# Squares of a retention head summed on VectorE before TensorE averages them, and the last head's statistics one output tile earlier

## The chip, the cores and the metric

One Trainium2 chip; the same program runs on 8 of its cores, each with its own 130 tokens of the sequence to deliver. There is no exchange between cores. The metric is the device time of the slowest core, in microseconds (us).

## The reference, cut to what matters

Two layers over 1024 tokens of width 1024. The first layer is a retention layer with 4 heads; each head gives 512 values per token, which are normalized over the head, multiplied by a gate and projected back.

```python
mu = jnp.mean(o, axis=-1, keepdims=True)
var = jnp.mean(jnp.square(o - mu), axis=-1, keepdims=True)
o = ((o - mu) * lax.rsqrt(var + NORM_EPS)).reshape(B, S, H * dv)
return (jax.nn.silu(g) * o) @ w_out
```

Around it stand adaLN modulation and RMS norms (x goes on as x + gate * rmsnorm(y)), a gated feed-forward layer with a short convolution, and a second layer with sliding-window attention. The change touches only the four lines above.

## The kernel before

Everything is held with features on the 128 partitions and tokens along the free dimension: a core works on a window of W = 260 tokens (130 own, the rest before them). A weight tile is 128x1024 float32 (512 KB). Products keep float32 precision by splitting: ScalarE copies the raw tile into the upper half (`w_hi`, L882), then VectorE (L1253) or, for every fourth tile, GpSimd (L1720) subtracts to get the rest, and TensorE makes three products for each pair (L422 to L424): 24 matmuls with 260 columns make one tile. Three split tiles exist at a time.

SyncE streams the raw pieces from HBM into 5 places in the stage of interest; a piece is only issued when the piece that last held its place was used, and the pieces are issued strictly in order. Between the weights stand "units", 512 KB pieces of modulation weights that VectorE alone reduces (L1236, and a small addition L1242 after every eighth). So one output tile brings two pieces, a unit and a weight.

The order of work on each engine is the order in which the code is written: an instruction that waits holds up all that stands behind it on its engine. Two stages matter:

- **Value stage** (weights 40 to 55, four tiles per head). For head h the values come out of TensorE, VectorE completes them into `ret_out` (L1501). TensorE averages them (`head_mean`, L627: 4 matmuls), VectorE subtracts the mean (`center`, L1474), ScalarE squares (`center_square`, L1020, into `ret_sq`, four tiles of 260 columns), TensorE sums the squares into columns (`head_variance`, L461), VectorE adds epsilon (L1274), GpSimd takes the root (L1710), VectorE makes a diagonal of it (`deviation`, L1279), TensorE spreads it (`root_spread`, L454), VectorE multiplies by it and by the gate (`normal`, L1482 and L1486), and `gated_hi` (ScalarE, L1024) and `gated_lo` (VectorE, L1490) split the result into `gated`, the input of the output products. These steps of a head are laid into the tiles of the next heads.
- **Output stage** (weights 56 to 71, tiles i = 0 to 15). The steps of the last head, number 3, are laid into tiles 0 to 4. Tile 6 is the first that needs head 3, so TensorE waits there for its `gated_lo` (semaphore `r_lo`).

GpSimd's own order in these stages is: root of head 2, split of weight 59, root of head 3, split of weight 63. ScalarE issues a transfer of the bias table (780 KB, L1093) at tile 6.

The small column sums, in the code:

```python
def mean_columns(squares, tiles, to):
    for j in range(squares.shape[2] // QB):
        for i, k in enumerate(tiles):
            last = pe.matmul(to[0:QB, j:j + 1], squares[:, k, QB * j:QB * j + QB], mean_d[:, 0:1],
                             start=(i == 0), stop=(i == len(tiles) - 1))
```

Of the kernel before, what the change touches and what calls it, by code (L numbers as in the profile page):

```python
# [21 lines left out]
ALU = mybir.AluOpType  # L22
# [7 lines left out]
RH = 4  # L30
# [142 lines left out]
COLUMNS = 384  # L173


def trunk(nc, x_d, xt_d, c_d, cols_d, stream_d, sinks_d, rel_d, hot_d, tab_d, ktab_d, qtab_d, pos_d, kmask_d, out):
# [5 lines left out]
    with ctx:  # L182
# [29 lines left out]
        def view(name, base, at, size, dt=F32):  # L212
            return put(name, size, dt, at=base + 4 * at)[0]
# [31 lines left out]
        o_sq = view("ret_sq", s_at, 14776, 4 * W).rearrange("p (t c) -> p t c", t=4)  # L245
# [44 lines left out]
        def bank(b, n=1):  # L290
            return ps[:, 512 * b:512 * (b + n)]
# [8 lines left out]
        def sem(name):  # L300
            return ctx.enter_context(nc.semaphore(name))
# [18 lines left out]
        ms_row_out, ms_turned, ms_ready = sem("ms_row_out"), sem("ms_turned"), sem("ms_ready")  # L320
# [7 lines left out]
        gs_in = sem("gs_in")  # L328
        o_out, mu_done, o_cent, o_sqd = (sem(n) for n in ("o_out", "mu_done", "o_cent", "o_sqd"))
        o_norm, r_mul, r_hi, r_lo = (sem(n) for n in ("o_norm", "r_mul", "r_hi", "r_lo"))  # L330
        xw_in, gate_ready, y_done, y_out = sem("xw_in"), sem("gate_ready"), sem("y_done"), sem("y_out")
        x_new, x_sq = sem("x_new"), sem("x_sq")
        h_tmp, h_hi, h_lo = sem("h_tmp"), sem("h_hi"), sem("h_lo")
# [81 lines left out]
        def _(pe):  # L415
            def w_ready(n):
                used(pe, PLACE[n])
                return (w_r[:, n % NW, 0, :].rearrange("p (k f) -> p k f", k=KT),
                        w_r[:, n % NW, 1, :].rearrange("p (k f) -> p k f", k=KT))

            def three(o, wh, wl, xh, xl, first, last):
                pe.matmul(o, wh, xh, start=first, stop=False)  # L422
                pe.matmul(o, wh, xl, start=False, stop=False)  # L423
                return pe.matmul(o, wl, xh, start=False, stop=last)  # L424
# [32 lines left out]
# [6 lines that stand above are left out]
                return last  # L463
# [29 lines left out]
            for n in range(N_Q, N_G):  # L493
                h, t = (n - N_Q) // 2, (n - N_Q) % 2
# [127 lines left out]
            def head_mean(h):  # L622
                pe.wait_ge(o_out, 4 * h + 4)
                if h > 0:
                    pe.wait_ge(o_cent, h)
                for t in range(4):
                    last = pe.matmul(bank(6)[:, 0:W], mean_d, o_sb[:, h % 3, t, :], start=(t == 0), stop=(t == 3))  # L627
                last.then_inc(mu_done, 1)

            def head_variance(h):  # L630
                pe.wait_ge(o_sqd, h + 1)
                if h > 0:
                    pe.wait_ge(o_norm, h)
                mean_columns(o_sq, range(4), bank(7)[:, COLUMNS:]).then_inc(ms_turned, 1)


            pe.wait_ge(a_lo, RH * KT)
# [47 lines left out]


            pe.wait_ge(o_out, 4 * RH)
            for i, (d, part) in enumerate(OUT_ORDER):
                n = N_OUT + i
                wh, wl = w_ready(n)  # L690
                if part == 0 and d >= 6:
                    pe.wait_ge(y_out, d - 5)
                if i == 0:
                    pe.wait_ge(r_lo, 2)
                if i == 6:
                    pe.wait_ge(r_lo, RH)
                for j in range(KT):
                    f = KT * part + j
                    last = three(bank(OUT_BANK[d])[:, 0:W], wh[:, j, :], wl[:, j, :], G[:, f, 0:W], G[:, f, W:2 * W],
                                 f == 0, f == 15)  # L700
                last.then_inc(w_done, 1)
                if i == 0:
                    root_spread(W, W // QB, bank(7))
                    head_mean(RH - 1)
                if i == 2:
                    head_variance(RH - 1)
                if i == 3:
                    root_spread(W, W // QB, bank(7))
                if 11 <= i:
                    y_squares(0, i - 11)  # L710
                    if i == 15:
                        for done in (5, 6):
                            y_squares(0, done)
# [157 lines left out]
        def _(act):  # L871
# [144 lines left out]
            def center_square(h):  # L1016
                act.wait_ge(o_cent, h + 1)
                if h > 0:
                    act.wait_ge(ms_turned, ROOT_HEADS + h)
                act.activation(o_sq, o_sb[:, h % 3], ACT.Square).then_inc(o_sqd, 1)  # L1020

            def gated_hi(h):
                act.wait_ge(r_mul, h + 1)
                act.activation(G[:, 4 * h:4 * h + 4, 0:W], o_sb[:, h % 3], ACT.Copy).then_inc(r_hi, 1)  # L1024
# [59 lines left out]
            act.wait_ge(w_done, N_OUT)  # L1084
            act.dma_start(xw, x_d[:, :, PRIOR:S]).then_inc(xw_in, 16)
            for i, (d, part) in enumerate(OUT_ORDER):
                if i == 1:
                    gated_hi(RH - 2)
                    center_square(RH - 1)
                if i == 4:  # L1090
                    gated_hi(RH - 1)
                if i == 6:
                    act.dma_start(bias[0:QB], bias_rows).then_inc(bias_in, 16)  # L1093
                    act.dma_start(kmask[0:QB], kmask_d).then_inc(kmask_in, 16)
                feed(N_OUT + i + 2)
                if part == 1:
                    y_take(0, d)
# [120 lines left out]
        def _(v):  # L1218
# [7 lines left out]
            def link(ins):  # L1226
                v.wait_ge(vector_own, mark(ins))
# [17 lines left out]
            def feed(n):  # L1245

                while fed[0] <= min(n, N_W - 1):
                    m = fed[0]
                    if not N_XT <= m < N_V:
                        units(sum(UNITS_BEFORE.get(i, 0) for i in range(m + 1)) - united[0])  # L1250
                    if m not in ON_POOL:
                        v.wait_ge(w_hi, m + 1)
                        v.tensor_tensor(w_r[:, m % NW, 1, :], landed(v, PLACE[m]),  # L1253
                                        w_r[:, m % NW, 0, :].bitcast(F32), ALU.subtract).then_inc(raw_used, 1)
                    fed[0] += 1
# [216 lines left out]
            def center(h):  # L1472
                v.wait_ge(mu_done, h + 1)
                v.scalar_tensor_tensor(o_sb[:, h % 3], along(bank(6)[:, 0:W], 4), -D / DV, o_sb[:, h % 3], ALU.mult,  # L1474
                                       ALU.add).then_inc(o_cent, 1)

            def deviation(h):
                root_diagonal(W, W // QB, bank(7)[:, COLUMNS:COLUMNS + W // QB], scale=D / DV)

# [8 lines left out]
            def gated_lo(h):  # L1488
                v.wait_ge(r_hi, h + 1)
                v.tensor_tensor(G[:, 4 * h:4 * h + 4, W:2 * W], o_sb[:, h % 3], G[:, 4 * h:4 * h + 4, 0:W].bitcast(F32),  # L1490
                                ALU.subtract).then_inc(r_lo, 1)

            for h in range(RH):
                for t in range(4):
                    n = N_V + 4 * h + t
                    feed(n + 2)
                    v.wait_ge(w_done, n + 1)
                    if n == N_V:
                        v.wait_ge(sigma_out, RH)
                    b = bank((4 * h + t) % 6)  # L1500
                    v.scalar_tensor_tensor(o_sb[:, h % 3, t, :], sigma[:, h, :], b[:, 0:1], b[:, 0:W], ALU.mult,  # L1501
                                           ALU.add).then_inc(o_out, 1)
                    if h > 0 and t == 0:
                        center(h - 1)
                    if h > 1 and t == 0:
                        normal(h - 2)
                    if h > 1 and t == 1:
                        gated_lo(h - 2)
                    if h > 0 and t == 3:
                        deviation(h - 1)  # L1510

# [65 lines left out]

            gate(0)
            for i in range(16):
                feed(N_OUT + i + 2)  # L1580
                if i == 0:
                    center(RH - 1)
                    normal(RH - 2)
                if i == 1:
                    gated_lo(RH - 2)
                if i == 2:
                    deviation(RH - 1)
                if i == 3:
                    normal(RH - 1)
                if i == 4:  # L1590
                    gated_lo(RH - 1)
# [316 lines left out]
```

## Time and profile before

| what | value |
|---|---|
| time, median of 3 runs | 1019.15 us (1017.01 to 1019.72) |
| time of the profiled execution | 1020.02 us |
| span of its slowest core (core 1) | 1018.2 us; the other cores 1005.9 to 1016.6 us |
| TensorE busy | 909.4 us, 89% |
| VectorE busy | 705.1 us, 69% |
| ScalarE, GpSimd busy | 442.2 us, 171.8 us |
| value stage | ends at 439 us on core 1 |
| output stage | 439 to 504 us on core 1 |

The span runs from a core's first to its last instruction; the time is 1.8 us more. Times of rows are microseconds from the span's start. All rows below are of core 1, the slowest. A matmul of float32 shows as two records where it is split, so 16 column sums are x32. A matmul's record is longer than its share of the engine: the next starts 0.12 us later at full clock, 0.22 us later at half clock.

### The profile page before, as it was taken

Reading aid. Unit: us, or ns where it says so; the run is one execution under the profiler, and the core shown is the slowest. Engines: PE = TensorE matmul, PEld = TensorE weight load, DVE = VectorE, ACT = ScalarE, POOL = GpSimd, SP = SyncE. Lnnn points to the kernel's source line nnn. Section 1 sums busy time; section 2 is a strip of 40 time slices with the busy share of each in tenths; the row PEclk is TensorE's granted clock in tenths of the full one; section 3 lists DMA queues with packets and bytes.
Section 4 is the critical chain, followed back from the end, with each engine's and each line's share of the span. In section 5 each row is a group of like instructions: output and inputs, shape, how many; then the busy total and the mean of one; then the engine's idle time right before and its main releaser. Section 6 shows DMA issues by size and latency. Waiting matters only on the chain.

```text
span 1018.2 us, 16496 instructions; the slowest of 8 cores (1005.9 to 1018.2 us)
## 1 busy us (share of the span) xinstructions
PE 909.4 (89%) x6616; PEld 837.0 (82%) x6616; DVE 705.1 (69%) x1092; ACT 442.2 (43%) x797; POOL 171.8 (17%) x144
## 2 busy tenths in 40 slices
PE   2189789999999989997999999999997879999896
PEld 1078788888899989987979999999786447999896
DVE  2665465877668778876667776788578625899853
ACT  1144352222313223323446666534355534898762
POOL 0000000000000001210245445411000000255422
PEclk9579899999999999889999999999998559999999
DMA  8886763333378799669916666699525004578670
GB/s 224 243 273 168 204 189 106 104 103 104 100 222 269 231 299 292 209 215 268 327 48 188 186 185 182 195 301 333 195 83 163 21 5 160 168 264 261 229 238 22
DMA packets 58915, 192.88 MB, mean 189 GB/s; under 512 B 6101, under 2 KB 13655, under 8 KB 58583
## 3 DMA queue, kind: packets, MB, share of 16 engines
q1 hardware_dynamic: 48384, 176.18, 54.1%
q10 hardware_dynamic: 10455, 15.65, 6.1%
q8 instruction: 52, 0.85, 0.3%
q14 instruction: 24, 0.20, 0.1%
HBM read 188.08 MB, written 3.73 MB: 188 GB/s over the span
## 4 chain that ended last, share of the span: by engine, by line
PE 45%; DVE 23%; DMA 17%; issue 6%; ACT 6%; POOL 2%; ACTq 1%; SPq 0%; DVEq 0%; POOLq 0%
DMA raw<-in_stream 17%; PE ps L422 11%; PE ps L423 10%; PE ps L424 10%; DVE w_split L1253 8%; DVE raw L1236 4%; ACT w_split L882 3%; PE ps L428 3%; PE ps L429 2%; PE ps L661 2%; PE ps L838 2%; PE ps L461 2%; PE ps L781 1%; POOL w_split L1720 1%; DVE conv L1599 1%
## 5 line engine op out<-in xcount | busy, mean ns | idle before, releaser
L1253 DVE TENSOR_TENSOR w_split<-raw,w_split 128x1024 fp32r<-128x1024 f32 x194 | 248.4, 1285 | 99.6 <-ACT w_split L882 98.9
L882 ACT ACTIVATE w_split<-raw 128x1024 fp32r<-128x1024 f32 x224 | 234.9, 1053 | 158.8 <-DMA raw<-in_stream 113.3
L1236 DVE SCALAR_TENSOR_TENSOR raw<-raw,c_row 128x1024 f32<-128x1024 f32 x112 | 153.5, 1380 | 41.6 <-DMA raw<-in_stream 41.1
L422 PE MATMUL ps<-tokens,w_split 128*128 128x260 f32 (+1 forms) x448 | 148.5, 331 | 33.3 <-DVE w_split L1253 28.6
L423 PE MATMUL ps<-tokens,w_split 128*128 128x260 f32 (+1 forms) x448 | 145.6, 325 | 0.0
L424 PE MATMUL ps<-tokens,w_split 128*128 128x260 f32 (+1 forms) x448 | 145.3, 324 | 0.0
L1720 POOL TENSOR_TENSOR w_split<-raw,w_split 128x1024 fp32r<-128x1024 f32 x30 | 72.5, 2418 | 425.5 <-ACT w_split L882 425.4
L422 PEld LDWEIGHTS ps<-tokens,w_split 128*128 128x128 f32 x448 | 89.0, 199 | 42.3 <-DVE w_split L1253 30.8
L422 PE MATMUL ps<-h_layer,w_split 128*128 128x260 f32 x384 | 109.8, 286 | 1.8 <-POOL h_layer L1739 0.9
L423 PE MATMUL ps<-h_layer,w_split 128*128 128x260 f32 x384 | 108.5, 283 | 0.0
L424 PE MATMUL ps<-h_layer,w_split 128*128 128x260 f32 x384 | 108.5, 283 | 0.0
L423 PEld LDWEIGHTS ps<-tokens,w_split 128*128 128x128 f32 x448 | 89.0, 199 | 5.8
L424 PEld LDWEIGHTS ps<-tokens,w_split 128*128 128x128 f32 x448 | 88.8, 198 | 5.6
L428 PE MATMUL ps<-h_layer,w_split 128*128 128x260 f32 x352 | 88.2, 292 | 0.9 <-DVE w_split L1253 0.9
L429 PE MATMUL ps<-h_layer,w_split 128*128 128x260 f32 x352 | 86.6, 283 | 0.0
L422 PE MATMUL ps<-scores,w_split 128*128 128x260 f32 (+1 forms) x256 | 72.8, 284 | 5.5 <-DVE w_split L1253 5.5
L422 PEld LDWEIGHTS ps<-h_layer,w_split 128*128 128x128 f32 x384 | 72.3, 188 | 3.7 <-issue 1.9
L424 PE MATMUL ps<-scores,w_split 128*128 128x260 f32 (+1 forms) x256 | 72.3, 282 | 0.0
L424 PEld LDWEIGHTS ps<-h_layer,w_split 128*128 128x128 f32 x384 | 72.3, 188 | 0.0
L423 PE MATMUL ps<-scores,w_split 128*128 128x260 f32 (+1 forms) x256 | 72.2, 282 | 0.0
L423 PEld LDWEIGHTS ps<-h_layer,w_split 128*128 128x128 f32 x384 | 72.2, 188 | 0.0
L428 PEld LDWEIGHTS ps<-h_layer,w_split 128*128 128x128 f32 x352 | 66.3, 188 | 2.0 <-DVE w_split L1253 1.4
(202 smaller groups left out, 2003.1 us busy)
## 6 DMA issues: line engine op xcount, KB each, us to landing
raw<-in_stream SPq DMA_DIRECT2D x328, 512.0 KB, 5.1
raw<-in_xt SPq DMA_DIRECT2D x8, 512.0 KB, 5.8
x_keys<-in_x ACTq DMA_DIRECT2D x2, 1528.0 KB, 10.5
gs_dram<-spare ACTq DMA_DIRECT2D x16, 130.0 KB, 2.7
silu_g<-gs_dram ACTq DMA_DIRECT2D x1, 2080.0 KB, 11.9
x_keys<-in_x ACTq DMA_DIRECT2D x1, 1040.0 KB, 17.1
qtab<-in_qtab ACTq DMA_DIRECT2D x1, 1040.0 KB, 8.9
bias_dram<-bias_row ACTq DMA_DIRECT2D x1, 1040.0 KB, 13.3
```

What stands on the lines that cost most here:

```text
L422: pe.matmul(o, wh, xh, start=first, stop=False)
L423: pe.matmul(o, wh, xl, start=False, stop=False)
L424: return pe.matmul(o, wl, xh, start=False, stop=last)
L428: pe.matmul(o, wh, x, start=first, stop=False)
L429: return pe.matmul(o, wl, x, start=False, stop=last)
L461: last = pe.matmul(to[0:QB, j:j + 1], squares[:, k, QB * j:QB * j + QB], mean_d[:, 0:1], start=(i == 0), stop=(i == len(tiles) - 1))
L661: pe.matmul(bank(5)[:, 0:3 * P], ident, tab[:, 0:3 * P], start=True, stop=True)
L838: last = pe.matmul(bank(4 + b)[HD * half:HD * half + HD, 0:W], vtok[0:rows, j, b, P * t + HD * half:P * t + HD * half + HD], pT[0:rows, g ...
L882: act.activation(w_r[:, m % NW, 0, :], landed(act, PLACE[m]), ACT.Copy).then_inc(w_hi, 1)
L1236: v.scalar_tensor_tensor(r, r, 1.0, c_row, ALU.mult, ALU.mult, accum_out=mods[:, u:u + 1]).then_inc(unit_used, 1)
L1253: v.tensor_tensor(w_r[:, m % NW, 1, :], landed(v, PLACE[m]), w_r[:, m % NW, 0, :].bitcast(F32), ALU.subtract).then_inc(raw_used, 1)
L1720: gp.tensor_tensor(w_r[:, m % NW, 1, :], landed(gp, PLACE[m]), w_r[:, m % NW, 0, :].bitcast(F32), ALU.subtract).then_inc(raw_used_pool, 1)
```

## The change

VectorE adds the four square tiles of a head to one (two additions, in place: 520 columns, then 260), and TensorE takes the columns of that tile alone: 4 matmuls in place of 16. In the value stage the additions stand on VectorE behind `gated_lo` of the head before. In the output stage, `head_mean(3)` moves ahead of tile 0, `head_variance(3)` from behind tile 2 to behind tile 1, and `root_spread` of head 3 from behind tile 3 to behind tile 2. ScalarE's and VectorE's steps of head 3 move ahead with them.

```diff
             def head_variance(h):
-                pe.wait_ge(o_sqd, h + 1)
+                pe.wait_ge(o_added, h + 1)
                 if h > 0:
                     pe.wait_ge(o_norm, h)
-                mean_columns(o_sq, range(4), bank(7)[:, COLUMNS:]).then_inc(ms_turned, 1)
+                mean_columns(o_sq, range(1), bank(7)[:, COLUMNS:]).then_inc(ms_turned, 1)
...
             pe.wait_ge(o_out, 4 * RH)
+            head_mean(RH - 1)
             for i, (d, part) in enumerate(OUT_ORDER):
...
                 if i == 0:
                     root_spread(W, W // QB, bank(7))
-                    head_mean(RH - 1)
+                if i == 1:
+                    head_variance(RH - 1)
                 if i == 2:
-                    head_variance(RH - 1)
-                if i == 3:
                     root_spread(W, W // QB, bank(7))
...
+                if i == 0:
+                    center_square(RH - 1)
                 if i == 1:
                     gated_hi(RH - 2)
-                    center_square(RH - 1)
...
+            def squares_added(h):
+
+                v.wait_ge(o_sqd, h + 1)
+                link(v.tensor_tensor(o_sq[:, 0:2], o_sq[:, 0:2], o_sq[:, 2:4], ALU.add))
+                v.tensor_tensor(o_sq[:, 0], o_sq[:, 0], o_sq[:, 1], ALU.add).then_inc(o_added, 1)
+
...
+                    if h > 0 and t == 1:
+                        squares_added(h - 1)
...
             for i in range(16):
+                if i == 0:
+                    center(RH - 1)
                 feed(N_OUT + i + 2)
                 if i == 0:
-                    center(RH - 1)
+                    squares_added(RH - 1)
                     normal(RH - 2)
                 if i == 1:
                     gated_lo(RH - 2)
+                    deviation(RH - 1)
                 if i == 2:
-                    deviation(RH - 1)
-                if i == 3:
                     normal(RH - 1)
                 if i == 4:
                     gated_lo(RH - 1)
```

VectorE's instructions at the start of the output stage, before the change (the first row is the split of weight 58; `raw` is a unit where `c_row` is read; the `gated` row is head 2's `gated_lo`):

```order
L1253 TENSOR_TENSOR w_split<-raw,w_split 128x1024
L1474 SCALAR_TENSOR_TENSOR ret_out<-ps,ret_out 128x1040
L1482 TENSOR_TENSOR ret_out<-ret_out,ps 128x1040
L1486 TENSOR_TENSOR ret_out<-ret_out,silu_g 128x1040
L1236 SCALAR_TENSOR_TENSOR raw_101,mods<-raw_101,c_row 128x1024
L1490 TENSOR_TENSOR gated<-ret_out,gated 128x4x260
L1236 SCALAR_TENSOR_TENSOR raw,mods<-raw,c_row 128x1024
L1242 TENSOR_TENSOR mods<-mods,cols 128x8
L1253 TENSOR_TENSOR w_split<-raw_102,w_split 128x1024
L1274 TENSOR_SCALAR small<-ps 65x4
L1279 TENSOR_TENSOR ms_diag<-tab,small 65x260
```

The same place on VectorE in the changed program, whose lines are numbered some higher:

```order
L1476 SCALAR_TENSOR_TENSOR ret_out<-ps,ret_out 128x1040
L1255 TENSOR_TENSOR w_split<-raw,w_split 128x1024
L1482 TENSOR_TENSOR ret_sq<-ret_sq 128x520
L1483 TENSOR_TENSOR ret_sq<-ret_sq 128x260
L1490 TENSOR_TENSOR ret_out<-ret_out,ps 128x1040
L1494 TENSOR_TENSOR ret_out<-ret_out,silu_g 128x1040
L1238 SCALAR_TENSOR_TENSOR raw_101,mods<-raw_101,c_row 128x1024
L1498 TENSOR_TENSOR gated<-ret_out,gated 128x4x260
L1276 TENSOR_SCALAR small<-ps 65x4
L1281 TENSOR_TENSOR ms_diag<-tab,small 65x260
L1238 SCALAR_TENSOR_TENSOR raw,mods<-raw,c_row 128x1024
L1244 TENSOR_TENSOR mods<-mods,cols 128x8
```

The pair of small operations for the root (L1274, L1279; now L1276, L1281) stood behind unit 79 and the split of weight 60, and now stands ahead of them.

TensorE where the value stage ends and tile 0 begins, before:

```order
L423 MATMUL ps<-tokens,w_split 128x260
L424 MATMUL ps<-tokens,w_split 128x260
L422 MATMUL ps<-gated,w_split 128x260
L423 MATMUL ps<-gated,w_split 128x260
L424 MATMUL ps<-gated,w_split 128x260
```

And the same place in the changed program:

```order
L424 MATMUL ps<-tokens,w_split 128x260
L425 MATMUL ps<-tokens,w_split 128x260
L628 MATMUL ps<-ret_out,tab 128x260 x4
L423 MATMUL ps<-gated,w_split 128x260
L424 MATMUL ps<-gated,w_split 128x260
```

The four matmuls of head 3's mean, which followed tile 0, now precede it.

## Rows read from the trace of the kernel before

**Rows 1.** The page: the span, and each engine's busy time

```profile
span 1018.2 us, 16496 instructions; the slowest of 8 cores (1005.9 to 1018.2 us)
PE 909.4 (89%) x6616; PEld 837.0 (82%) x6616; DVE 705.1 (69%) x1092; ACT 442.2 (43%) x797; POOL 171.8 (17%) x144
```

**Rows 2.** Windows: busy time of each engine, clock granted, DMA share, GB/s

```profile
440.00:460.00 20.00, 18.34 (x145) 17.61 (x144) 15.91 (x19) 5.28 (x6) 3.80 (x3) 0.91 0.56 190
470.00:472.00 2.00, 2.00 (x11) 2.00 (x10) 1.61 (x3) 0.00 (x0) 0.00 (x0) 0.50 0.83 209
484.00:500.00 16.00, 15.76 (x142) 15.55 (x142) 11.73 (x15) 7.14 (x13) 3.75 (x2) 1.00 0.98 313
```

**Rows 3.** TensorE in order of time, output stage: start, us, what, idle before

```profile
439.07 0.40 PE L422 MATMUL ps<-gated,w_split 128*128 128x260 f32 x1 [0.58 <-DVE ret_out L1501]
453.90 0.39 PE L422 MATMUL ps<-gated,w_split 128*128 128x260 f32 x1 [1.60 <-POOL w_split L1720]
468.33 0.36 PE L422 MATMUL ps<-gated,w_split 128*128 128x260 f32 x1 [3.55 <-DVE gated L1490]
480.60 0.39 PE L422 MATMUL ps<-gated,w_split 128*128 128x260 f32 x1 [1.85 <-DVE w_split L1253]
```

**Rows 4.** The chain that ended last: start, us, what

```profile
442.66 1.77 PE ps L627 x8
...
469.36 8.78 DMA raw<-in_stream
```

**Rows 5.** TensorE in order of time, column sums in the value stage

```profile
412.91 2.42 PE L461 MATMUL ps<-tab,ret_sq 128*65 128x1 f32 x32 [0.55 <-ACT ret_sq L1020]
415.20 0.56 PE L422 MATMUL ps<-tokens,w_split 128*128 128x260 f32 x1
415.56 0.42 PE L423 MATMUL ps<-tokens,w_split 128*128 128x260 f32 x1
431.93 2.05 PE L461 MATMUL ps<-tab,ret_sq 128*65 128x1 f32 x32
433.84 0.36 PE L422 MATMUL ps<-tokens,w_split 128*128 128x260 f32 x1
```

**Rows 6.** VectorE in order of time, both stages

```profile
412.25 1.23 DVE L1490 TENSOR_TENSOR gated<-ret_out,gated 128x1040 fp32r<-128x1040 f32 x1
431.27 1.23 DVE L1490 TENSOR_TENSOR gated<-ret_out,gated 128x1040 fp32r<-128x1040 f32 x1
440.62 1.21 DVE L1253 TENSOR_TENSOR w_split<-raw,w_split 128x1024 fp32r<-128x1024 f32 x1
446.87 1.24 DVE L1486 TENSOR_TENSOR ret_out<-ret_out,silu_g 128x1040 f32<-128x1040 f32 x1
453.90 1.22 DVE L1253 TENSOR_TENSOR w_split<-raw,w_split 128x1024 fp32r<-128x1024 f32 x1
456.31 0.42 DVE L1279 TENSOR_TENSOR ms_diag<-tab,small 65x260 f32<-65x260 f32 x1 [1.12 <-POOL small L1710]
460.34 1.24 DVE L1486 TENSOR_TENSOR ret_out<-ret_out,silu_g 128x1040 f32<-128x1040 f32 x1
464.81 3.38 DVE L1490 TENSOR_TENSOR gated<-ret_out,gated 128x1040 fp32r<-128x1040 f32 x1
```

**Rows 7.** VectorE's short operations, value stage, by line: duration min, median, max

```profile
L1501 DVE SCALAR_TENSOR_TENSOR ret_out<-spare,ps x16: 476/483/491, 377.6 to 438.5; 128x260 f32<-128x260 f32 x16
```

**Rows 8.** GpSimd in order of time, output stage

```profile
451.21 2.63 POOL L1720 TENSOR_TENSOR w_split<-raw,w_split 128x1024 fp32r<-128x1024 f32 x1 [11.05 <-ACT w_split L882]
...
464.66 2.43 POOL L1720 TENSOR_TENSOR w_split<-raw,w_split 128x1024 fp32r<-128x1024 f32 x1 [8.39 <-ACT w_split L882]
```

**Rows 9.** ScalarE in order of time, output stage

```profile
449.13 1.06 ACT L1020 ACTIVATE ret_sq<-ret_out 128x1040 f32<-128x1040 f32 x1
450.09 1.99 ACT L882 ACTIVATE w_split<-raw 128x1024 fp32r<-128x1024 f32 x2
```

**Rows 10.** The transfer issued alone at 449.3: size, us to landing

```profile
raw<-in_stream SPq DMA_DIRECT2D x1, 512.0 KB, 3.7
```

More of the change, by code:

```diff
@@ L330, in trunk @@
         o_norm, r_mul, r_hi, r_lo = (sem(n) for n in ("o_norm", "r_mul", "r_hi", "r_lo"))
+        o_added = sem("o_added")
         xw_in, gate_ready, y_done, y_out = sem("xw_in"), sem("gate_ready"), sem("y_done"), sem("y_out")
```

## The prediction

> **What bounds the kernel now.** I read the page first: TensorE is busy 89% of a span of 1018.2 us, so whatever does not reach TensorE's end of the output stage does not count [rows 1]. Then the windows of the two stages: in the middle (440 to 460 us) TensorE has gaps and the DMA engines are used to 0.56 only, while from 484 to 500 us they are used to 0.98 and carry 313 GB/s; clock granted in between falls to 0.50, which is 1.2 of 2.4 GHz, for short stretches [rows 2]. Then TensorE in order of time: it enters the output stage at 439.07, starts tile 3 at 453.90 after a wait for GpSimd's split of weight 59, waits 3.55 us for head 3's `gated_lo` before tile 6 (468.33), and waits again before tile 9 (480.60), now for the split of a weight that had landed late [rows 3]. The chain of work says why late: a transfer issued at 469.36, when VectorE had freed a place, needed 8.78 us [rows 4]. So the output stage has two bounds in series: VectorE's chain up to tile 6, then the stream of pieces.
>
> **Value stage: the columns and the additions.** TensorE's 16 column sums kept it from 431.93 to 433.84, 1.91 us; four keep it about 0.5 us: 1.4 us less per head. VectorE's two additions I cost from the nearest rows: 260 columns take 0.48 us [rows 7], 1040 columns 1.23 us [rows 6], so 0.96 ns a column more; 520 columns 0.73, and with 0.03 us to hand over between dependent ones 0.73 + 0.03 + 0.48 = 1.24 us. They come behind `gated_lo` of the head before, and there lies the catch. Head 1: `gated_lo` starts 412.25 and leaves VectorE at 413.4; additions until 414.65; columns until 415.2. Before, the columns began at 412.91 and the next tile at 415.20: no change [rows 5, 6]. Head 2: `gated_lo` from 431.27, additions until 433.7, columns until 434.2, against 433.84: +0.35. Head 0 has no `gated_lo` ahead; I take 0 (at best -1.4, TensorE's saving; at worst +0.3). VectorE's later start on what follows adds some 0.15. **Sum of the value stage: +0.5 us**, bounds -1.4 and +1.2 (all three heads as head 2).
>
> **Output stage, on TensorE and VectorE** (times as if it still began at 439.07). The mean takes 1.9 us (as at 442.66 [rows 4] with its hand-over), `center` ends at 442.25, squares 1.06 us until 443.35, and only then, in ScalarE's order, the upper half of weight 58 until 444.4 [rows 9]. VectorE, which split weight 58 at 440.62 before [rows 6], does so until 445.6, adds until 446.8, and ends `normal(2)` at 449.2 (before: 446.87 + 1.24 = 448.1). ScalarE's `gated_hi(2)` and the upper half of weight 59 end at 451.2, as they did, since the squares that stood between them (449.13) are gone [rows 9]. So GpSimd splits weight 59 until 453.9 as before [rows 8]. TensorE: tile 0 until 443.8 (24 matmuls at 0.12 us), spread of head 2, tile 1 until 447.1; the columns wait for `normal(2)`'s first product (448.05) and end 448.55; tile 2 until 451.45.
>
> Now the queue that decides: VectorE has head 3's epsilon done at 451.6, but GpSimd's order has the root **behind** the split of weight 59. The root comes back 1.12 us after 453.9 (as the idle time before 456.31 shows), the diagonal ends at 455.4. VectorE stands still from 451.6 to 455.0, with unit 79 and the split of weight 60 behind that wait. TensorE waits at `root_spread` until 455.45 and starts tile 3 at 455.9: 2.0 us later than 453.90 [rows 3]. On VectorE: unit 79 and its small addition until 456.7 (before 451.7, though that small addition then ran beside GpSimd until 453.9), weight 60 until 457.9 (before 453.90 + 1.22 = 455.1), `normal(3)` until 460.3 (before 460.34 + 1.24 = 461.6: 1.3 earlier), unit 80 and weight 61 until 461.5 and 462.6 (before 457.9 and 459.0), unit 81 463.8, weight 62 464.95 (before 464.9), `gated_lo(3)` until 466.15. Before, `gated_lo(3)` took 3.38 us, because GpSimd's split of weight 63 ran from 464.66 beside it [rows 6, 8]; now weight 63 is issued at 461.5 at the earliest and lands 3.7 us later [rows 10], so the two do not meet. Tile 6 therefore starts about 466.2 against 468.33: **-2.1 us**. TensorE can be there: tiles 3 to 5 end at 464.6 at full clock, 466.3 with one half-clock stretch.
>
> **The stream of pieces.** What freed a place from 454 on, before: 453.9, 454.2, 455.1, 457.9, 459.0, 462.7, 464.9, 469.3; now: 453.9, 456.6, 457.9, 461.5, 462.6, 463.8, 465.0, 467.3. A piece alone lands after 3.7 us [rows 10]; in a busy stretch one follows the other in 0.524 MB / 313 GB/s = 1.67 us [rows 2]. With these two numbers the seventh lands at 468.6 before and 470.2 now, 1.6 us later; with 1.3 us per piece, 0.5 us later. I take 1.1. From there on transfers are due without a break in both kernels, and tile 9 and the later ones wait for them, not for `gated_lo(3)` [rows 3, 4]. So the 2.1 us won at tile 6 turn into a longer wait at tile 9, and the end of the output stage moves by the stream: **+1.1 us** (bounds: -2.1, if tile 6 decides; +2.0, as much as tile 3 is late).
>
> **Sum.** +0.5 + 1.1 = +1.6 us; the feed-forward stage behind is untouched and moves with it. The profiled execution's time was 1020.0 us (span 1018.2), 0.9 above the median of 1019.15; I add the sum to the median: **1020.7 us**.
>
> **Rivals.** (1) *The gain at tile 6 is kept.* If transfers keep up (they have slack on cores that did not wait at tile 9), the stage ends 2.1 - 0.5 = 1.6 us earlier, and if the half-clock stretch that followed the 3.55 us wait (0.50 from 470 to 472 [rows 2]), worth some 1.7 us, goes with the wait, 3.3 us earlier: 1017.5 to 1015.9 us. For it: the slowest core's wait of 1.85 us at tile 9 is the worst case of the stream. Against it: the new still stand of 4 us at `root_spread` can bring such a stretch itself.
> (2) *Slower by the clock.* TensorE's small columns become idle time in the value stage (412.1 to 414.7, 431.9 to 433.7) and 4 us of idle in the output stage. Behind the wait and the columns at 412.91 the matmuls ran with 0.42 us records, at half clock [rows 5]. If two more stretches of that kind come, each worth 1.7 us, the sum is +5.0: 1024.1 us. It decides from the second one on. The Trainium skill (TensorE: Matmul & The Clock Gate, "What's actually happening") says that the throttled clock is the default and activity releases it, so it sides with this rival, in which idle time replaces small matmuls; the rows above show a fall after a stretch that was half small columns already, so the trace does not separate the two.
> (3) *It changes nothing:* additions and removed columns balance, root and stream stay within slack: 1019.2 +- 0.5 us. For it: VectorE was idle for 4.1 of the 20 us from 440 to 460 [rows 2]. Against it: its still stand at the root lies where nothing else can be drawn ahead.
>
> **How the numbers follow.** Forecast 0.48; rival 1 0.19, half of it beyond 3 us; rival 2 0.14; rival 3 0.19. A change under 0.3% (3 us) can hardly be told from none here. Faster by more: 0.10. Slower by more: rival 2 and the upper end of the forecast, 0.17. Within: 0.73. The range leaves out the far half of rival 1 and the far part of rival 2: 1017.2 to 1023.6 us.
>
> **What would show it.** Right: additions of 0.73 and 0.48 us; value stage as long as before; `ms_diag` of head 3 waiting some 3.4 us for GpSimd's root; tile 3 about 2 us later after the stage's start, tile 6 about 2 us earlier, `gated_lo(3)` at 1.2 us instead of 3.38; a longer wait at tile 9. Wrong: tile 9 as early as tile 6 allows (rival 1), more 0.50 stretches (rival 2), or a root that isn't waited for.

## The result, and the profile after

The changed kernel took **1024.14 us** (median of 12 runs, 1021.99 to 1025.91), the kernel before 1018.99 us beside it (median of 12). The ratio is 1.0047, 95% interval 1.0032 to 1.0062: slower by 5 us, where +1.6 us and a range up to 1023.6 were forecast. A second chip gave 1.0032, interval 1.0012 to 1.0052 (the last experiments). In some executions, of either kernel, the cores of one half of the chip show a lower granted clock and the time is longer; the ratios leave these out. The slowest core of the profiled execution is core 5; it ends the value stage at 439.3 us, 1.2 us behind core 1 before, so its rows can be laid beside those ahead of the prediction with that much of a shift.

The page of after, the lines that answer to [rows 1]:

```profile
span 1023.3 us, 16312 instructions; the slowest of 8 cores (1007.8 to 1023.3 us)
PE 907.0 (89%) x6520; PEld 834.6 (82%) x6520; DVE 706.2 (69%) x1100; ACT 441.8 (43%) x797; POOL 172.2 (17%) x144
```

Windows of core 5, columns as in [rows 2]:

```profile
440.00:460.00 20.00, 15.41 (x105) 14.56 (x106) 13.09 (x20) 6.05 (x6) 4.41 (x3) 0.90 0.54 189
458.00:462.00 4.00, 4.00 (x21) 4.00 (x20) 3.96 (x4) 0.65 (x1) 0.00 (x0) 0.50 0.53 202
470.00:472.00 2.00, 2.00 (x19) 2.00 (x18) 2.00 (x1) 1.51 (x3) 1.03 (x1) 1.00 0.97 304
484.00:500.00 16.00, 14.11 (x126) 13.90 (x127) 12.95 (x15) 6.90 (x11) 2.37 (x1) 1.00 0.90 293
```

From 440 to 460 TensorE is busy 15.4 of 20 us, and was 18.3. The half-clock stretch at 470 to 472 [rows 2] is gone from there; another stands at 458 to 462. Wider windows of the two slowest cores, core 1 before, then core 5 after:

```profile
410.00:440.00 30.00, 28.80 (x221) 27.82 (x221) 22.81 (x33) 10.86 (x11) 4.25 (x3) 0.83 0.70 227
460.00:484.00 24.00, 18.61 (x140) 18.21 (x140) 16.37 (x18) 8.28 (x11) 2.43 (x1) 0.93 0.91 260
```

```profile
410.00:440.00 30.00, 25.01 (x168) 24.09 (x166) 25.41 (x36) 10.10 (x10) 3.90 (x3) 0.83 0.60 203
460.00:484.00 24.00, 21.90 (x157) 21.49 (x156) 16.10 (x20) 7.78 (x10) 2.39 (x1) 0.87 0.93 283
```

On these two cores the clock of the value stage is the same, 0.83. The stretch behind 415 us stood there before as well. Over both stages half clock goes from 17.1 us on core 1 to 20.5 on core 5, all of it in the output stage, where one stretch lasts twice as long.

TensorE of core 5 in order of time: value stage, then output stage (start, us, what, idle before):

```profile
415.29 1.04 PE L462 MATMUL ps<-tab,ret_sq 128*65 128x1 f32 x8 [2.76 <-DVE ret_sq L1483]
416.77 0.42 PE L425 MATMUL ps<-tokens,w_split 128*128 128x260 f32 x1
...
421.89 0.28 PE L425 MATMUL ps<-tokens,w_split 128*128 128x260 f32 x1
...
456.35 1.24 PE L455 MATMUL ps<-ms_diag,tab 65*128 65x260 f32 x2 [3.62 <-DVE ms_diag L1281]
457.81 0.42 PE L425 MATMUL ps<-gated,w_split 128*128 128x260 f32 x1
...
462.77 0.28 PE L424 MATMUL ps<-gated,w_split 128*128 128x260 f32 x1
...
479.15 0.39 PE L423 MATMUL ps<-gated,w_split 128*128 128x260 f32 x1 [1.93 <-DVE w_split L1255]
...
485.18 0.39 PE L423 MATMUL ps<-gated,w_split 128*128 128x260 f32 x1 [1.36 <-DVE w_split L1255]
...
489.04 0.39 PE L423 MATMUL ps<-gated,w_split 128*128 128x260 f32 x1 [0.70 <-POOL w_split L1731]
```

Four column sums (x8) in place of sixteen [rows 5], but behind 2.76 us of idle time, and then matmuls with 0.42 us records, that is half clock, until 421.8. The same again in the output stage: 3.62 us of waiting at `root_spread`, and half clock from there to 462.7. Tile 6 has no wait any more (3.55 us before [rows 3]). Tile 9 waits 1.93 us (1.85 before [rows 3]), and now tiles 10 and 11 wait behind it, 1.36 and 0.70 us.

VectorE of core 5 in order of time:

```profile
414.08 0.69 DVE L1482 TENSOR_TENSOR ret_sq<-ret_sq 128x520 f32<-128x520 f32 x1
414.80 0.43 DVE L1483 TENSOR_TENSOR ret_sq<-ret_sq 128x260 f32<-128x260 f32 x1
...
445.55 1.23 DVE L1255 TENSOR_TENSOR w_split<-raw,w_split 128x1024 fp32r<-128x1024 f32 x1 [2.09 <-ACT w_split L883]
446.70 0.69 DVE L1482 TENSOR_TENSOR ret_sq<-ret_sq 128x520 f32<-128x520 f32 x1
...
452.58 0.15 DVE L1276 TENSOR_SCALAR small<-ps 65x4 f32<-65x4 f32 x1
455.87 0.43 DVE L1281 TENSOR_TENSOR ms_diag<-tab,small 65x260 f32<-65x260 f32 x1 [3.13 <-POOL small L1721]
...
465.80 1.23 DVE L1498 TENSOR_TENSOR gated<-ret_out,gated 128x1040 fp32r<-128x1040 f32 x1
...
469.00 3.11 DVE L1238 SCALAR_TENSOR_TENSOR raw<-raw,c_row 128x1024 f32<-128x1024 f32 x1 [0.82 <-DMA raw<-in_stream]
```

And GpSimd of the same core:

```profile
452.42 2.45 POOL L1731 TENSOR_TENSOR w_split<-raw,w_split 128x1024 fp32r<-128x1024 f32 x1 [11.18 <-ACT w_split L883]
454.83 1.00 POOL L1721 TENSOR_TENSOR small<-small 65x4 f32<-65x4 f32 x1
468.64 2.39 POOL L1731 TENSOR_TENSOR w_split<-raw,w_split 128x1024 fp32r<-128x1024 f32 x1 [12.81 <-ACT w_split L883]
```

The root of head 3 stands behind the split of weight 59, and VectorE stands still for 3.13 us. `gated_lo(3)` takes 1.23 us, not 3.38; what GpSimd's split of weight 63 now lengthens is the unit at 469.00, 3.11 us instead of 1.22.

**An account by stage.** Core by core the stages scatter by 1 to 2 us, so sizes below are means over all eight cores of one profiled execution. The value stage runs from the first head mean to the start of the last value matmul, the output stage from there to the end of its last matmul.

| kernel | value stage | idle, half clock in it | output stage | idle, half clock in it |
|---|---|---|---|---|
| before | 47.7 us | 1.3, 5.5 | 64.3 us | 6.9, 7.3 |
| after | 48.5 | 5.6, 6.2 | 67.3 | 9.8, 10.4 |
| after, second chip | 48.8 | 6.1, 5.7 | 67.2 | 9.6, 10.9 |

A stage's length is its work at full clock, its idle time, and half of its time at half clock. Output stage: idle +2.9, half clock +3.1/2, columns gone -1.4: +3.0 us. Starts of tiles in the output stage, from the end of the value stage (means over the eight cores): tile 3 15.7 before and 17.7 after, tile 6 29.8 and 28.6, tile 9 40.7 and 40.0, tile 10 44.0 and 45.0, tile 11 47.1 and 49.7, tile 14 57.4 and 60.7. What lies behind the output stage took 513.3 and 514.2 us, within the scatter.

### The profile page after: what moved, and what is told of

Read it like the earlier page. It is cut to its first block, busy times and chain, and to the rows that moved or that the text cites. A ratio compares the mean times of both kernels' runs of the same rounds, so it can differ in the third digit from the quotient of the medians.

```text
span 1023.3 us, 16312 instructions; the slowest of 8 cores (1007.8 to 1023.3 us)
## 1 busy us (share of the span) xinstructions
PE 907.0 (89%) x6520; PEld 834.6 (82%) x6520; DVE 706.2 (69%) x1100; ACT 441.8 (43%) x797; POOL 172.2 (17%) x144
## 4 chain that ended last, share of the span: by engine, by line
PE 52%; DVE 22%; DMA 11%; issue 6%; ACT 5%; POOL 2%; ACTq 1%; DVEq 0%; POOLq 0%
PE ps L423 13%; PE ps L424 12%; PE ps L425 12%; DMA raw<-in_stream 11%; DVE w_split L1255 8%; DVE raw L1238 4%; ACT w_split L883 3%; PE ps L429 2%; PE ps L430 2%; PE ps L662 2%; PE ps L839 2%; PE ps L462 2%; POOL w_split L1731 1%; PE ps L782 1%; DVE conv L1610 1%
```

## The experiments

Ratios are to the kernel before on the same chip, in brackets the 95% interval. "Mean core" is the mean of the cores' spans over 8 to 14 executions of a kernel and some 30 of before, good to 0.3 to 0.8 us; it tells small differences better than the slowest core does. A stage's length comes from one profiled execution, and a difference of two such means over eight cores is good to some 0.7 us.

### Which half of the change costs

The additions for heads 0 to 2 alone (order of before):

```diff
-                pe.wait_ge(o_added, h + 1)
+                if h < RH - 1:
+                    pe.wait_ge(o_added, h + 1)
+                else:
+                    pe.wait_ge(o_sqd, h + 1)
```

> The additions for heads 0 to 2 alone; head 3's steps stand where they stood before the change and its columns come from four square tiles. Theory (the loss comes from the output stage, where VectorE stands still for GpSimd's root): the value stage gets 0.8 us longer at most, the output stage keeps its 64.3 us from the last value matmul to its last matmul (mean over the 8 cores), the time is 0 to 1 us above the kernel before. Rival 1 (the additions in the value stage carry the loss, through late places or more half-clock stretches): +3 us or more. Rival 2 (cores shift against each other by chance): nothing visible.

Ratio 1.0006 [0.9981, 1.0031]; mean core 1012.8 us against 1011.6 of before; value stage 49.1 us with 5.5 of idle and 7.9 at half clock, output stage 64.9.

The output part alone (value stage of before):

```diff
-                pe.wait_ge(o_added, h + 1)
+                if h == RH - 1:
+                    pe.wait_ge(o_added, 1)
+                else:
+                    pe.wait_ge(o_sqd, h + 1)
```

> The output stage of the changed kernel whole (order and the additions for head 3), the value stage as before. Theory: nearly all of the loss, +3 to +4 us; the stage lasts 67 us instead of 64.3 (mean over cores), the transfers of unit 79 to weight 61's successors are issued 2 to 3.5 us later than before, and weight 67 lands 3 us later. Rival 1 (value stage): within 1 us of the kernel before.

Ratio 0.9996 [0.9969, 1.0023]; mean core 1012.9; value stage 46.5, output stage 66.4.

The new order of the output stage, no additions anywhere:

```diff
-                    squares_added(RH - 1)
```

> The new order in the output stage without any addition (16 column sums for every head). VectorE then reaches head 3's epsilon about as early as TensorE lets it, and still waits for the root behind the split of weight 59. Theory: VectorE's additions (1.2 us) are hidden in that wait, so the loss stays: +2.5 to +4 us, stage 66.5 to 67 us. Rival (the additions in the output stage are the loss): within 1 us of before.

Ratio 0.9992 [0.9959, 1.0025]; mean core 1012.1; value stage 46.7, output stage 65.9.

The intervals of the slowest core tell none of the three from before. The mean core and the stages do: +1.3 us for the additions in the value stage, +1.4 for the output part, of which the order alone makes +0.5 (its stage is 1.6 us longer, that of the output part 2.1). All three expectations missed in part: the value stage grew by 1.4 us and not by 0.8 at most, and the output part and the order alone, expected at +3 to +4 and +2.5 to +4 us, cost less than half of that in time. No single half carries the loss.

Pooled over the profiles of the first group and the last (five kernels without additions in the value stage, four with them, the filled one aside), the value stage is 47.0 us without and 48.7 with them; idle goes from 1.1 to 5.7 us, the columns saved are 3 x 1.4, and half clock goes from 4.3 to 6.4 us. So the schedule of the additions costs +0.4 us (4.6 - 4.2) and the clock +1.1 (2.2/2), this last good to 0.4 us.

### The root ahead of the split

GpSimd takes head 3's root before it splits weight 59:

```diff
                 root(QB, W // QB)
-                feed(N_V + 4 * h + 11)
+                if h != RH - 2:
+                    feed(N_V + 4 * h + 11)
```

> The changed kernel with GpSimd's root of head 3 ahead of its split of weight 59. Theory in its plain form (the order on GpSimd is the cause): the root comes 2.2 us earlier, unit 79 and weight 60 free their places 2 us earlier, the stage gets back 2 to 3 us of its 3. Rival (GpSimd's split and VectorE's two-input operations exclude each other, so the split just holds VectorE later): VectorE waits only 1.1 us for the root, but its next operation takes 3 us beside the split; the places come free within 0.7 us of the changed kernel's times and the time stays within 1 us of the changed kernel's.

Ratio 1.0037 [0.9999, 1.0075]; mean core 1015.4 (before 1011.6); output stage 66.6, against 67.3 of the changed kernel. The theory that the root's place behind the split is the cost fell; its rival stood. Core 3 of this kernel, VectorE:

```profile
450.26 2.56 DVE L1281 TENSOR_TENSOR ms_diag<-tab,small 65x260 f32<-65x260 f32 x1 [1.12 <-POOL small L1721]
```

and GpSimd:

```profile
449.23 1.00 POOL L1721 TENSOR_TENSOR small<-small 65x4 f32<-65x4 f32 x1 [11.57 <-DVE small L1276]
450.20 2.34 POOL L1731 TENSOR_TENSOR w_split<-raw,w_split 128x1024 fp32r<-128x1024 f32 x1
```

The root comes at once, but the diagonal, 0.43 us elsewhere, now runs beside the split and ends with it: 2.56 us. TensorE waits 3.75 us at `root_spread`, against 3.62 in the changed kernel.

### The split of weight 59 nearly taken away

GpSimd splits 32 of the tile's 1024 columns; the kernel leaves out the rest of that lower half.

```diff
+                        c = 32 if m == N_OUT + 3 else 1024
-                        gp.tensor_tensor(w_r[:, m % NW, 1, :], landed(gp, PLACE[m]), w_r[:, m % NW, 0, :].bitcast(F32),
+                        gp.tensor_tensor(w_r[:, m % NW, 1, 0:c], landed(gp, PLACE[m])[:, 0:c],
```

In the new order:

> The changed kernel with GpSimd's split of weight 59 cut to 32 of 1024 columns; it leaves out the rest of that tile's lower half, so its output stage takes a stale lower half for one weight tile. Theory (head 3's root waits for that split, and VectorE with it): the root comes back at once, unit 79, weight 60, unit 80 and weight 61 free their places 2.2 us earlier, tile 3 starts 2 us earlier, and the stage shortens from 66.8 to 64.5 us. Rival (the stream of pieces is late for another reason, such as the bias transfer): stage 66 us or more. It is to be read against the same cut in the kernel before.

In the old order:

> The kernel before with the same cut of GpSimd's split of weight 59 to 32 columns (the rest of that lower half is left out). There the split holds VectorE's small addition for 2.2 us and TensorE's tile 3 for 1.6 us. Theory: places come free 2 us earlier here too, stage from 64.3 to 63 us or less; what the new order loses against the old one shrinks from 2.5 us to 1.5 us or less, the rest being VectorE's additions and the later bias transfer. Rival: stage unchanged at 64 us, since head 3's gated_lo and the split of weight 63 decide.

The chip of these two and the next two grants a third level of clock, 0.81, in stretches: mean clocks are 0.89 to 0.90 on cores 4 to 7 and 0.91 to 0.93 on cores 0 to 3. So the mean core is that of cores 0 to 3, and so are the output stages of these two kernels, in which cores 0 to 3 show no 0.81. New order: ratio 0.9992 [0.9952, 1.0033], mean core 1014.7 (before 1015.0), output stage 64.8 us. Old order: 0.9974 [0.9935, 1.0013], 1012.5, 62.4. Each order's output stage gains about 2 us by it, and a difference of 2.4 is left of 3.1 (cores 0 to 3 of the profiles without the cut): the split is mainly a cost that both kernels pay, not what sets the new order back. The expectation of at most 1.5 us of difference missed.

### The wait filled

The first experiment's kernel, with two matmuls between the squares and the column sums whose result nothing reads:

```diff
+                    pe.wait_ge(o_sqd, h + 1)
+                    for _ in range(2):
+                        pe.matmul(bank(6)[:, 0:3 * P], ident, tab[:, 0:3 * P], start=True, stop=True)
                     pe.wait_ge(o_added, h + 1)
```

> The kernel with the additions in the value stage alone, plus two full-width matmuls of a table (their result is used by nothing) on TensorE between the squares and the columns of heads 0 to 2, where it otherwise sits idle. Theory (in the value stage the loss is the clock: idle time took the place of small matmuls, and 6.7 us at half clock, mean over cores of three profiles with additions, took the place of 4.3): half-clock time in the value stage falls to 4.5 us or less, and the stage (first mean to last value matmul) from 49 to 47.5 us; the time is that of the kernel before within 1 us. Rival (VectorE's late additions themselves, not the clock): the stage stays at 48.5 us or gets longer by the added matmuls.

Ratio 0.9975 [0.9944, 1.0007]. The value stage takes 47.3 us, against 49.1 without the two matmuls on another chip, and 2.1 us of idle in place of 5.5: work that computes nothing makes the stage shorter. No core shows half clock in the stage, though 6.1 us of it, in the mean, are at this chip's 0.81. The mean core (1015.8 against 1015.0 +- 0.7) doesn't tell.

### The bias transfer out of the way

ScalarE issues the transfers of the bias (780 KB) and the key mask at tile 12 instead of 6:

```diff
-                if i == 6:
+                if i == 12:
                     act.dma_start(bias[0:QB], bias_rows)
```

In the changed kernel:

> The changed kernel with the transfers of the bias table and the key mask (877 KB) issued at output tile 12 instead of 6. Theory (the stage's end is set by the stream of pieces, and these transfers stand in it between weight 64 and weight 67, 2.9 us later than before): weights 65 to 67 land 3 us earlier or more, tile 9 no longer waits, and the stage shortens from 67 to 64 us; the time falls by 2 to 3 us. Rival (TensorE's and VectorE's own chain sets the end): stage 66 us or more.

Ratio 1.0007 [0.9971, 1.0042]; mean core 1015.9 (before 1015.0). Over all eight cores, weight 67 lands 42.0 us after the value stage's end (landings are medians of the cores), tile 11 starts at 45.8 us, tile 14 at 56.5, and the output stage takes 64.9 us.

In the kernel before:

> The kernel before, with one edit: the transfers of the bias and of the key mask (the two that start at output tile 6) start at output tile 12. Theory (these transfers cost only where the order of the change delays them, because they then stand between weights 64 and 67): in the old order weight 67 lands 42.7 us after the end of the value stage with them early, and little changes with them late; the output stage stays at 64.3 us within 0.7 and the kernel at the time of before within 2 us. Rival (the transfers cost this stage about 2 us in either order, and their removal says nothing on the change): the stage falls to about 62.3 us, weight 67 lands at about 40 us, and the kernel gains 1.5 to 2.5 us.

Ratio 1.0014 [0.9991, 1.0038]; mean core 1014.4 (before 1013.0 on this chip). Weight 67 lands at 41.8, tile 14 starts at 56.4, output stage 64.9.

The changed kernel again, on the chip of this last group:

> The changed kernel itself once more, on the chip of the others of this call, as their anchor. Theory (a value part of 1.3 us and an output part of 1.4 us in the mean core, more in the slowest): value stage 48.5 us against 47.2 of before, output stage 67 us against 64.3, mean core 3 us over before. Rival (a good part of the 5 us was that chip's or that day's): the two stages differ by less than 1 us together.

Ratio 1.0032 [1.0012, 1.0052]; mean core 1016.4, +3.4 us. Weight 67 lands at 46.1, tile 14 starts at 60.6.

Four cells, then, of tile 14's start: with the early bias 57.4 us in the old order and 60.6 to 60.7 in the new, with the late bias 56.4 and 56.5 (55.9 in the kernel of the next experiment). The stage's length says the same: 64.3 and 67.3 us with the early bias, 64.9 and 64.9 with the late one. **The changed kernel's output stage loses 3.3 us at tile 14 with the bias transfer where it was, and nothing without it.** These cells hold the change as a whole; the order alone, with the early bias, has tile 14 at 59.3 us. The late bias wins the kernel before nothing: its tile 14 starts 1.0 us earlier, but the transfer now stands beside tile 15's weight, and the time doesn't fall.

### Both costs covered

The changed kernel with the two filling matmuls and the late bias (both edits as above):

> The changed kernel, with both suspected costs covered: two matmuls of 384 columns, whose result nothing uses, fill TensorE's wait for the additions of heads 0 to 2, and the transfers of the bias and of the key mask start at output tile 12. Theory (the two costs are apart and add up): the value stage is at 47.3 us (48.5 in the changed kernel), the output stage at 64.7 us (67.3), and the kernel stands 3 to 4 us below the changed kernel of the same chip, at the time of before within 1 us. Rival (the time is lost later whatever these two stages take): both stages fall and the kernel stays within 1 us of the changed one.

Ratio 0.9997 [0.9979, 1.0014]; mean core 1013.6, 2.8 us below the changed kernel on this chip and 0.6 above before. Value stage 46.6 us, output stage 65.6: the two costs add up as expected, a little under the 3 to 4 us. Windows of the slowest cores (columns as in [rows 2]), first the changed kernel's run, core 6, then this one's, core 3:

```profile
400.00:440.00 40.00, 33.56 (x229) 32.09 (x228) 33.76 (x48) 12.21 (x12) 7.55 (x5) 0.87 0.69 227
464.00:484.00 20.00, 17.40 (x133) 17.18 (x132) 13.47 (x15) 5.58 (x8) 2.40 (x1) 0.91 0.97 292
```

```profile
400.00:440.00 40.00, 36.83 (x271) 33.05 (x271) 37.45 (x54) 13.30 (x13) 7.11 (x5) 1.00 0.72 236
464.00:484.00 20.00, 18.35 (x149) 17.77 (x149) 16.04 (x18) 6.16 (x10) 2.36 (x1) 1.00 0.92 290
```

TensorE ahead of the column sums, again the changed kernel (head 1; head 2's wait is 1.80 us), then this one (heads 1 and 2; a filling matmul is L635, x4 for two):

```profile
414.77 1.04 PE L462 MATMUL ps<-tab,ret_sq 128*65 128x1 f32 x8 [3.52 <-DVE ret_sq L1483]
```

```profile
417.90 1.56 PE L635 MATMUL ps<-tab 128*128 128x384 f32 x4 [1.35 <-ACT ret_sq L1027]
...
435.46 1.56 PE L635 MATMUL ps<-tab 128*128 128x384 f32 x4 [0.67 <-ACT ret_sq L1027]
437.17 0.63 PE L462 MATMUL ps<-tab,ret_sq 128*65 128x1 f32 x8 [0.15 <-DVE ret_sq L1489]
```

With the wait filled the clock stays at 1.00 from 400 to 440 us (0.87 without), and no core of the eight shows any half clock in the value stage. That is more than the additions had brought: the kernels without additions have 4.3 us of half clock there. The filling was not run in the kernel before, so it shows that filling a wait buys back clock, and how much of it was the additions' rests on the pooled 2.2 us. And the chain of waits, changed kernel, then this one:

```profile
473.57 12.02 DMA raw<-in_stream
```

```profile
469.44 6.06 DMA raw<-in_stream
...
477.94 7.22 DMA raw<-in_stream
```

The transfer of 12.02 us is weight 67; beside the bias transfer it takes that long, and without it 7.4 us on core 3.

### A candidate for a faster kernel

The kernel before with the late bias, and weight 59's split given to VectorE:

```diff
-ON_POOL = {n for n in range(N_V, N_W) if n % 4 == 3 and not N_KV <= n < N_DOWN1}
+ON_POOL = {n for n in range(N_V, N_W) if n % 4 == 3 and not N_KV <= n < N_DOWN1 and n != N_OUT + 3}
```

> The kernel before, with the transfers of the bias and of the key mask at output tile 12 and weight 59's low half split on VectorE instead of GpSimd, so that no split of 2.4 us stands beside VectorE's work of the last head. Theory (VectorE is held while GpSimd splits, and the places of the stream come free later for it): VectorE's own split costs it 1.2 us, the hold of about 2.4 us is gone, tile 3 starts 1 us or more earlier and the output stage is 1 to 2 us shorter than with the late bias alone. Rival (VectorE is the engine that is short there, and 1.2 us more on it costs as much as the hold did): the stage is that of the late bias alone, within 0.5 us.

Ratio 1.0035 [1.0018, 1.0053]; mean core 1015.8. Tile 3 starts at 14.2 instead of 15.7, as the theory had it, but tile 6 at 30.7 instead of 29.7, and the stage takes 64.3 us against 64.9: the rival's answer. `gated_lo(3)` still meets the split of weight 63 (3.38 us on core 0). No kernel here beats the one before clear of the noise.

## Why the prediction was wrong, step by step

**What held.** The additions: 0.69 and 0.43 us against 0.73 and 0.48, with one exception that the working didn't see: head 0's first addition meets a split on GpSimd on seven of the eight cores and takes 1.9 to 2.5 us there (2.03 on core 5, from 394.80). Nothing gained on the schedule of the value stage: +0.4 us against +0.5. The still stand of VectorE at the root, `ms_diag` late, tile 3 +2.0 us (predicted +2.0), `gated_lo(3)` at 1.23 us, tile 6 -1.2 us in the mean (predicted -2.1), tile 6's gain lost at tile 9 and behind it. On core 5 `gated_lo(3)` ends at 467.0 us and tile 6 starts at 468.4 without a wait, so it was TensorE at half clock that kept the rest of the 2.1 us. The order in which places came free held as well: weight 62 was issued 2.2 us later (2.3 worked out), weight 63 3.5 (3.6), weight 65 2.2 earlier (2.0).

**What failed first: the clock had no term in the sum.** I summed the value stage as if idle time and small columns were the same to TensorE. They aren't: 2.2 us more at half clock, in the mean of the cores, cost it 1.1 us, and the filled wait gave back more than that. In the output stage half clock grew by 3.1 us, 1.5 us of time. This was rival 2, with a chance of 0.14 and 2 stretches of 1.7 us. Its kind was right. That its time of 1024.1 us is the one measured is luck: the clock is only some 2.6 us of the two stages' loss in the mean, and on the slowest cores 3.4 us more at half clock, 1.7 us of time. Of the long stretches on core 5 the one in the value stage (415.3 to 421.8) stood there before, and only the one at `root_spread` (456.35 to 462.7) is longer than its counterpart. The Trainium skill (TensorE: Matmul & The Clock Gate, "What's actually happening") names activity as what releases the full clock; the filled wait agrees, 1.00 granted in place of 0.87 in the value stage. I had set that rule aside because rows 5 show a fall behind small columns as well; that was no reason for a chance so low.

**What failed second: the stream term, +1.1 us.** The stage grew by 3.0 us, and weight 67 landed 3.3 us later. The working counted the pieces of the stream and their places, and left out the other transfer in the stage. (With the measured 1.67 us per piece it gave 1.6 us; the 1.3 us per piece that brought it down to 1.1 has no row, and neither figure holds that transfer.) Weight 63 is issued 3.5 us later and lands at 27.8 us after the value stage's end, not 24.7. ScalarE has its upper half ahead of the bias transfer in its order, so that starts at 27.75 and not 24.9. ScalarE of core 5, the changed kernel, where weight 63 landed at 467.42:

```profile
467.50 1.06 ACT L883 ACTIVATE w_split<-raw 128x1024 fp32r<-128x1024 f32 x1 [3.62 <-DMA raw<-in_stream]
467.52 0.36 ACTq L1095 DMA_DIRECT2D bias<-bias_dram  x1
```

There its 780 KB run beside weights 64 to 67, which tiles 9 to 11 wait for; before, the larger part had run while tile 6 waited anyway. That the transfer makes the difference is shown by the four cells (the Trainium skill, DMA: Bandwidth & Descriptors, "Queues, rings and completion order", has the DMA engines take packets from their queues in turn, and the 12.02 us of weight 67 against 7.4 agree); this path to its later start is read from the traces and wasn't cut by itself.

**Rival 1** (the gain at tile 6 kept) and **rival 3** (no change) are refuted. What the clock and the stream cost in the output stage can't be parted fully. With the late bias half clock is 8.8 us in the kernel before and 8.6 in the changed one (7.2 with the waits filled), so the 3.1 us more that the change has with the early bias are gone too: part of the clock's cost there comes and goes with the late weights. Why the same 3.6 us wait at `root_spread` is followed by full clock at first in the kernel with both costs covered stays open. So does how much of the slowest core's 5.2 us lies outside the two stages: core 5 is 1.2 us behind core 1 of before at the end of the value stage and 1.8 at the end of the output stage, and 3.3 us are added in a part that the change leaves alone, in which the cores of one execution lie up to 9 us apart. The two stages' means account for 3.8 us (4.7 with the pooled value stage). The mean core of the changed kernel is 3.4 us above before on the second chip; on the first it is 1014.5, which is 2.9 above before in the first group of experiments, as the cores of the runs beside it are not on record.

## What to carry to other kernels

Before small work is taken off TensorE, ask what stands in its place: if it is idle time, price the clock too, by the length of the half-clock stretches that the trace has elsewhere. And list every transfer of the stage, the ones that another engine issues from its own place in the order above all: here a delay of 3 us in one piece put a transfer of 780 KB beside exactly those that TensorE waits for.

## What the runs showed of the hardware

Operations of VectorE on SBUF that met GpSimd's split of 128x1024 did not run beside it but ended only after it: the diagonal of 65x260 took 2.56 us in place of 0.43 and ended 0.3 us behind the split, a unit 3.11 in place of 1.22 and `gated_lo` 3.38 in place of 1.23, both 1.1 us behind it, which is about their own length. Putting the small operation ahead of the split on GpSimd therefore gained nothing, as VectorE's next one fell into it. All three read two tensors from SBUF. An operation whose second input is in PSUM ran beside the same kind of split at its usual length (core 1 of the kernel before, VectorE, then GpSimd):

```profile
408.22 1.23 DVE L1482 TENSOR_TENSOR ret_out<-ret_out,ps 128x1040 f32<-128x1040 f32 x1
```

```profile
407.18 2.41 POOL L1720 TENSOR_TENSOR w_split<-raw,w_split 128x1024 fp32r<-128x1024 f32 x1 [3.50 <-ACT w_split L882]
```

The Trainium skill (GPSIMD Engine Reference, "1. Specifications") says that GpSimd shares its SBUF interfaces with VectorE and contends with operations that have two SBUF inputs; the rows agree, and their ends, behind the split by about the operation's own length, are those of an exclusion rather than of a slowdown.
